# A shortened routing chain and a rebuilt VectorE order in the first expert of a one-core decoder layer

## The diff under test

The mask is computed in two parts: tiles 0 to 4 while tile 7 is projected, tiles 5 to 7 behind the last norm. Ranks within a group come from one comparison of all pairs, a mask, a difference and a sum. The norm folds its last operations and works in halves. On GpSimd the gather of expert 2 stands ahead of the scatters. On VectorE in expert 0 the weight pieces come first; the numbers of the table's rows, the gates and the second rows stand behind them, the gates (`row_gates(0)`, which the first scatter waits for) after the turn of expert 1's rows.

```diff
@@ -128,6 +128,7 @@
 LNQ_IN = 16 * 2 * NQ
 
 SKIP0 = NT - 3
+ROUTE_PARTS = ((0, NT - 3), (NT - 3, NT))
 STATS_DVE = (0, 1, 3, 6)
 STATS_ACT = (2, 4, 5, 7)
@@ -708,13 +711,13 @@
             first_gather(0)
             pool.wait_ge(S["xgB_in"], 16)
             first_gather(1)
-            scatter(0)
-            scatter(1)
             pool.wait_ge(S["xBt_ok"], 1)
             pool.wait_ge(S["xTt_ok"], 1)
             pool.wait_ge(S["xgB_in"], 32)
             pool.wait_ge(S["xg_in"], 16 * (NB - 1))
             first_gather(2)
+            scatter(0)
+            scatter(1)
 
             def add_first(b):
@@ -1128,89 +1131,138 @@
...
+                if i >= 2:
+                    turn_x1(i - 2)
+                    pe.wait_ge(S["res_ok"], 2 * (i - 2) + 1)
+                out_half(i, 0, range(NK // 2))
+                if i == NT - 1:
+                    sum_groups(NT - 4)
+                out_half(i, 0, range(NK // 2, NK))
+                if i >= 2:
+                    pe.wait_ge(S["res_ok"], 2 * (i - 2) + 2)
+                out_half(i, 1, range(NK))
...
+            turn_x1(NT - 2)
+            pe.wait_ge(S["tokc_ok"], 13 + NQ)
+            pe.wait_ge(S["res_ok"], 2 * NT - 2)
+            pe.wait_ge(S["mask_ok"], 1)
+
+            def positions(part):
+
+                t0, t1 = ROUTE_PARTS[part]
+                if part == 0:
+                    pe.matmul(posb[:, :, :], zb[:, 0:P], zb[:, 0:(NT + 1) * NE], start=True, stop=False, skip_group_check=True)
+                pe.matmul(posb[:, t0:t1, :], trib[:, :], rmb[:, t0:t1, :], start=False, stop=False, skip_group_check=True)
+                for j in range(t0, t1):
+                    last = pe.matmul(posb[:, j + 1:, :], oneb[:, :], rmb[:, j:j + 1, :].to_broadcast([P, NT - j, NE]),
+                                     start=False, stop=(j == NT - 1), skip_group_check=True)
+                last.then_inc(S["pos_ps"], 1)
+
+            positions(0)
+            sum_groups(NT - 3)
+            spin(3, pp[1][:, 0:GLA_W])
+            for half in range(2):
+                logits(NT - 2, half)
+            turn_x1(NT - 1)
+            sum_groups(NT - 2)
+            spin(3, pp[1][:, 0:GLA_W])
+            for half in range(2):
+                logits(NT - 1, half)
+            spin(3, pp[1][:, 0:GLA_W])
             sum_groups(NT - 1)
 
-            pe.wait_ge(S["x1t_ev"], NT)
-            spin(34)
-            pe.wait_ge(S["tokc_ok"], 13 + NQ)
-            pe.wait_ge(S["mask_ok"], 1)
-            pe.matmul(po[:, 0:NT * NE], trib[:, :], rmb[:, :, :], start=True, stop=False, skip_group_check=True)
-            for j in range(NT):
-                last = pe.matmul(po[:, (j + 1) * NE:(NT + 1) * NE], oneb[:, :], rmb[:, j:j + 1, :].to_broadcast([P, NT - j, NE]),
...
+            def first_tokens(part):
+
+                t0, t1 = ROUTE_PARTS[part]
+                pe.wait_ge(S["oneh_ok"], 2 * part + 1)
+                spare_tokens(0, t0, t1)
+                pe.wait_ge(S["oneh_ok"], 2 * part + 2)
+                whole_tokens(0, t0, t1)
 
             pe.wait_ge(S["idb_ok"], 1)
+            first_tokens(0)
+            spin(19)
+            pe.wait_ge(S["mask_ok"], 2)
+            positions(1)
+            spin(6)
+            first_tokens(1)
@@ -1312,29 +1366,32 @@
             def pe_block(b, nxt, buf=0, nbuf=0):
                 if first_block(b):
                     pe.wait_ge(S["selm_ok"], 3 * NQ + 2)
+                    spare_gu(b, range(0, 1))
                     spread_slots(1)
-                    spare_gu(b, range(0, 2))
+                    spare_gu(b, range(1, 2))
                     first_transposes()
                     spare_gu(b, range(2, NF))
+                    pe.wait_ge(S["xTl_ok"], 1)
                 else:
                     spare_gu(b)
-                pe.wait_ge(S["xTl_ok"], b + 2)
+                    pe.wait_ge(S["xTl_ok"], b + 2)
                 rows_gu(b, 0)
-                if first_block(b):
-                    slot_tokens(2)
-                    slot_gates(2)
                 pe.wait_ge(S["hB_ok"], b + 1)
                 pe.transpose(pz[1][:, 2 * P:3 * P], hB[:, :], ident[:, :]).then_inc(S["hTB_ps"], 1)
                 rows_gu(b, 1)
                 if first_block(b):
-                    spread_slots(2)
+                    slot_tokens(2)
 
                 spare_y(b, range(0, 2))
                 pe.wait_ge(S["hA_ok"], b + 1)
                 for f in range(NF):
                     last = pe.transpose(gA[:, f * P:(f + 1) * P], hA[:, f * P:(f + 1) * P], ident[:, :])
                 last.then_inc(S["hTA_ps"], 1)
+                if first_block(b):
+                    spread_slots(2)
                 spare_y(b, range(2, NF))
+                if first_block(b):
+                    slot_gates(2)
 
                 if first_block(b):
                     pe.wait_ge(S["first_ok"], 6)
@@ -1616,39 +1673,52 @@
...
-
-            exps(0, NT - 1)
+                    x1_turned(i - 2, [(0, NK, 2)])
+                if i == NT - 1:
+                    act.wait_ge(S["mixl_ok"], NT)
+                    exps(0)
+                if i >= 2:
+                    x1_blocked(i - 2)
+                if i == NT - 1:
+                    act.wait_ge(S["ob_ps"], 2 * NT)
+                    piece_hi(0, 0)
+                    groups_out(NT - 3)
+                act.wait_ge(S["bn_ok"], 4 * i + 4)
+                act.activation(rst[:, 0:1], rst[:, 0:1], ACT.Ln).then_inc(S["lrs_ok"], 1)
+                act.wait_ge(S["lrs_ok"], 2 * i + 1)
+                act.activation(rst[:, 1:2], rst[:, 0:1], ACT.Exp, scale=-0.5).then_inc(S["lrs_ok"], 1)
+            act.wait_ge(S["lgm_ps"], NT - 2)
+            x1_turned(NT - 2, [(0, NK, 2)])
+            x1_blocked(NT - 2)
+            groups_out(NT - 2)
+            act.wait_ge(S["lgm_ps"], NT - 1)
+            x1_turned(NT - 1, [(0, NK // 2, 1), (NK // 2, NK, 2)])
+            x1_blocked(NT - 1)
             groups_out(NT - 1)
-            exps(NT - 1, NT)
-            x1_blocked(NT - 1)
-            for p in range(2, NPIECE):
+            exps(1)
+            for p in range(1, NPIECE):
                 piece_hi(0, p)
@@ -2038,44 +2082,103 @@
...
+            def route_mask(part):
+
+                t0, t1 = ROUTE_PARTS[part]
+                n = t1 - t0
...
                 dve.wait_ge(S["rexp_ok"], part + 1)
...
+                link(dve.tensor_tensor(sel, by_group(rs[:, t0:t1, :]), by_group(bc(rb[:, :], n)), ALU.add))
+                dve.tensor_tensor(pair[:, :, :, 0:3], sel[:, :, :, 0:3], sel[:, :, :, 1:4], ALU.add).then_inc(S["route_step"], 1)
+                dve.tensor_tensor(pair[:, :, :, 3:5], sel[:, :, :, 0:2], sel[:, :, :, 2:4], ALU.add).then_inc(S["route_step"], 1)
+                step[0] += 2
+                link(dve.tensor_tensor(pair[:, :, :, 5:6], sel[:, :, :, 0:1], sel[:, :, :, 3:4], ALU.add))
+                link(dve.tensor_reduce(sums, pair, AX.X, ALU.max))
+
+                link(dve.tensor_tensor(rge[:, groups, :, :], rows.unsqueeze(2).to_broadcast([P, m, EPG, EPG]),
+                                       rows.unsqueeze(3).to_broadcast([P, m, EPG, EPG]), ALU.is_ge))
+                link(dve.tensor_tensor(rge[:, groups, :, :], rge[:, groups, :, :],
+                                       rlow[:, :, :].unsqueeze(1).to_broadcast([P, m, EPG, EPG]), ALU.mult))
+                link(dve.tensor_tensor(rdif[:, groups, :, :], rge[:, groups, :, :], rge[:, groups, :, :].rearrange("p n a b -> p n b a"),
+                                       ALU.subtract))
+                link(dve.tensor_reduce(rord[:, t0:t1, :, :].rearrange("p i g j -> p (i g) j"), rdif[:, groups, :, :], AX.X, ALU.add))
+                dve.tensor_tensor(rgk[:, t0:t1, :], rord[:, t0:t1, NGRP, :], bc(rtop[:, 0, :], n), ALU.is_equal).then_inc(S["route_step"], 1)
+                step[0] += 1
+                link(dve.tensor_tensor(rek[:, t0:t1, :, :], rord[:, t0:t1, 0:NGRP, :],
+                                       rtop[:, 1, :].unsqueeze(1).unsqueeze(1).to_broadcast([P, n, NGRP, EPG]), ALU.is_lt))
+                best = rgk[:, t0:t1, :].unsqueeze(3).to_broadcast([P, n, NGRP, EPG])
+                dve.tensor_tensor(by_group(rmb[:, t0:t1, :]), rek[:, t0:t1, :, :], best, ALU.mult).then_inc(S["mask_ok"], 1)
+                link(dve.tensor_tensor(by_group(rmask[:, t0:t1, :]), rek[:, t0:t1, :, :], best, ALU.mult))
...
+            def first_keys(part):
+
+                t0, t1 = ROUTE_PARTS[part]
+                dve.wait_ge(S["pos_ps"], part + 1)
+                link(dve.scalar_tensor_tensor(skey[:, 0, t0:t1], posb[:, t0:t1, 0], 1.0, rmask[:, t0:t1, 0], ALU.add, ALU.mult))
+                slot_hits(0, 0, t0, t1)
+                slot_hits(0, 1, t0, t1)
+
+            for i in range(NT):
+                if i + 1 < NT:
+                    mix_lo(i + 1)
+                if i == NT - 1:
+                    dve.wait_ge(S["gsum_ok"], 6 + 2 + EPG - 1)
+                    dve.wait_ge(S["tokc_ok"], 13 + NQ)
```

(256 more changed lines are left out.)

127 lines of the change are left out of this document (30 added, 97 removed).

## The computation

```python
x = layer_norm(ALPHA * x + mix, ln1_g[l], ln1_b[l])
ffn = grouped_moe(x, router_w, router_bias, w1[l], w3[l], w2[l])
x = layer_norm(ALPHA * x + ffn, ln2_g[l], ln2_b[l])
...
scores = jax.nn.sigmoid((t @ router_w).astype(jnp.float32))
sel = scores + router_bias.astype(jnp.float32)
grp = sel.reshape(T, N_GROUPS, EXPERTS_PER_GROUP)
grp_score = jnp.sum(lax.top_k(grp, 2)[0], axis=-1)
_, top_group = lax.top_k(grp_score, 1)
...
masked_sel = jnp.where(expert_mask, sel, -jnp.inf)
_, top_idx = lax.top_k(masked_sel, TOP_K)
top_w = jnp.take_along_axis(scores, top_idx, axis=1)
top_w = top_w / jnp.sum(top_w, axis=-1, keepdims=True)
...
for e in range(N_EXPERTS):
    h = jax.nn.silu(t @ w1[e]) * (t @ w3[e])
    y = y + gate[:, e:e + 1] * (h @ w2[e])
```

## Baseline

| what | value |
|---|---|
| median of 3 runs | 959.28 us (958.55 to 962.02) |
| the profiled execution's own time | 959.35 us |
| its span | 957.7 us |
| PE busy | 907.1 us, 95% |
| DVE busy | 630.0 us, 66% |
| ACT busy | 482.1 us, 50% |
| POOL busy | 281.8 us, 29% |
| PE busy from 527 to 539, to 551, and from 551 to 575 us | 10.53 of 12.00, 11.66 of 12.00, 20.10 of 24.00 us |
| PE busy from 650 to 900 us | 250.00 of 250.00 us |
| first matmul of expert 1, 2, 3 | 580.90, 604.63, 627.72 us |

### Profiler output for the unedited kernel

The page is one execution under the profiler, slowest core; times in us unless marked ns, Lnnn a source line. Parts: engine busy times, 40 slices in busy tenths (PEclk is TensorE's granted clock), DMA queues, the critical chain, the costliest instruction groups (busy, mean ns, idle before and its releaser), DMA issues.

```text
span 957.7 us, 16841 instructions
## 1 busy us (share of the span) xinstructions
PE 907.1 (95%) x6272; PEld 704.8 (74%) x6272; DVE 630.0 (66%) x833; ACT 482.1 (50%) x756; POOL 281.8 (29%) x250
## 2 busy tenths in 40 slices
PE   9999999999999999979999989999999999999970
PEld 7788999897777777758888667677777777777750
DVE  4211732666564665686655898888888888888785
ACT  3221532225564464662222616666666666666683
POOL 3000000000000000022000078666666666666334
PEclk9999999999999999999999999999999999999995
DMA  9301111001010030028632279999999999999973
GB/s 263 72 23 44 45 45 44 1 1 45 23 44 23 23 78 28 17 92 322 255 132 110 89 213 267 331 352 352 328 334 328 334 335 326 323 321 330 341 268 149
DMA packets 102140, 168.90 MB, mean 176 GB/s; under 512 B 24949, under 2 KB 48685, under 8 KB 102080
## 3 DMA queue, kind: packets, MB, share of 16 engines
q1 hardware_dynamic: 88720, 143.74, 43.7%
q0 software_dynamic: 10320, 23.18, 10.1%
q10 hardware_dynamic: 3040, 1.19, 0.5%
HBM read 143.81 MB, written 24.54 MB: 176 GB/s over the span
## 4 chain that ended last, share of the span: by engine, by line
PE 85%; DVE 6%; ACT 3%; DMA 3%; issue 2%; POOL 1%; SPq 0%; POOLq 0%; DVEq 0%; ACTq 0%
PE bank L896 11%; PE bank L898 11%; PE bank L897 11%; PE pz L896 7%; PE pz L897 7%; PE pz L898 7%; PE pz L1252 5%; PE bank L1356 3%; PE pz L1012 3%; PE pz L1279 3%; PE bank L1350 3%; PE bank L1357 3%; PE bank L1090 3%; PE bank L1106 2%; POOL slot_tokens L688 1%
## 5 line engine op out<-in xcount | busy, mean ns | idle before, releaser
L2014 DVE TENSOR_TENSOR el<-er,eh 128x1024 fp32r<-128x1024 f32 x192 | 223.9, 1219 | 29.9 <-ACT eh L1603 29.8
L1603 ACT ACTIVATE eh<-er 128x1024 fp32r<-128x1024 f32 x192 | 189.8, 1050 | 7.7 <-PE pz L898 7.7
L635 POOL MEMSET rw<- 128x128 f32 x1 | 0.2, 207 | 415.1 <-DVE mix L1938 415.1
L1945 DVE TENSOR_TENSOR_SCAN Qs<-Qs,own 128x128 f32<-128x128 f32 (+7 forms) x48 | 65.0, 1354 | 69.7 <-ACT Qs L1490 69.7
L896 PE MATMUL bank<-xT_hi,w_hi 128*128 128x512 f32 (+1 forms) x264 | 106.1, 402 | 1.9 <-DVE xT_lo L1830 1.9
L896 PE MATMUL pz<-eh,xh 128*128 128x512 f32 x256 | 102.8, 402 | 1.1 <-DVE xl L2035 1.1
L898 PE MATMUL bank<-xT_hi,w_lo 128*128 128x512 f32 (+1 forms) x264 | 102.4, 388 | 0.0
L897 PE MATMUL bank<-xT_lo,w_hi 128*128 128x512 f32 (+1 forms) x264 | 101.9, 386 | 0.0
L897 PE MATMUL pz<-el,xh 128*128 128x512 f32 x256 | 99.9, 390 | 0.0
L898 PE MATMUL pz<-eh,xl 128*128 128x512 f32 x256 | 99.8, 390 | 0.0
L762 POOL DMA_INDIRECT xg<-x_scratch,tabQ x52 | 82.3, 1582 | 15.8 <-issue 15.8
(11 more groups left out here) (358 smaller groups left out, 1830.1 us busy)
## 6 DMA issues: line engine op xcount, KB each, us to landing
er<-in_w_dram SPq DMA_DIRECT2D x192, 512.0 KB, 7.6
w_raw<-in_w_in_dram SPq DMA_DIRECT2D x21, 512.0 KB, 3.8
x_row<-in_x_dram SPq DMA_DIRECT2D x8, 512.0 KB, 8.9
xres<-in_x_dram SPq DMA_DIRECT2D x8, 512.0 KB, 5.7
sum_scratch<-x SPq DMA_DIRECT2D x8, 512.0 KB, 4.0
x_scratch<-x1p SPq DMA_DIRECT2D x8, 512.0 KB, 2.6
cx<-sum_scratch SPq DMA_DIRECT2D x8, 512.0 KB, 7.6
out_dram<-cx SPq DMA_DIRECT2D x5, 512.0 KB, 3.0
```

The lines of the kernel that those rows point to most:

```text
L1603: act.activation(eh[:, p, :], er[:, p, :], ACT.Copy).then_inc(S["eh_ok"], 1)
L1945: dve.tensor_tensor_scan(Qs[:, h, 0:W][:, ::-1], Qs[:, h, 0:W][:, ::-1], own1[:, T - W:][:, ::-1], 0.0, ALU.mult, ALU.max).then_inc(S["sca ...
L2014: dve.tensor_tensor(el[:, p, :], er[:, p, :], eh[:, p, :].bitcast(F32), ALU.subtract).then_inc(S["el_ok"], 1)
```

## Forecast, written ahead of the run

No single engine bounds the changed stretch: TensorE waits for routing and expert 0's rows, and is never idle from about 650 us. A 7 to 8 us gain is spent, plus 1.8 us at expert 3, giving 961 us, range 950 to 968.

## Timing with the edit

New time over old: 1.0105, so slower.

The changed kernel took 968.98 us (median of 7 runs, 967.33 to 973.22) against 959.5 us for the kernel before (7 runs). The ratio is 1.0105, 95% interval 1.0089 to 1.0121, so about 1% more; the medians lie 9.5 us apart. The profiled execution took 972.12 us, 3.1 us above the median of its kernel, and its span was 970.3 us; that of before took 959.35 us, with a span of 957.7 us. So the two traces lie 12.6 us apart in span, 3 us more than the medians do.

The account below looks back on a forecast made before the run.

Parts of the forecast that it names:

- the gain at the front: Expert 1 would start near 573.5 us instead of 580.90, a gain of 7 to 8 us.
- a late table: Scatters end near 601 us, so expert 3 starts near 629.5 instead of 627.72: gain spent, and 1.8 us more.
- The mask chain behind the last score: Mask work after the last score: estimated at 3.6 us instead of 5.4, with five tiles hoisted and fewer links.
- The last score: Behind the last norm: the shorter norm and earlier score give about 2.7 us.
- Expert 0's transposes: The transposes, which wait for the gather, would start near 549 us instead of 553.73.
- the weight pieces: Inside expert 0: putting weight pieces first removes about 3 us of waits.
- the length of the scatters: Sixteen scatters on GpSimd, 27.2 us before, would run from near 574 us to near 601.
- the steps behind the table: After the scatters land, the table's read and index take 8.2 us; expert 3's gather then starts near 613 us.
- the forecast's way to the other side: Scatters at about 1.3 us each, expert 3's rows landing near 616 us; most front gain survives, about 952 us.
- its 11 us: Expert 3's gather would start near 613 us and land near 624.
- the landing of the last scatter: Scatters must land before the table is read; estimated at 4 us.
- a small net loss: Whole kernel: expert 3 1.8 us later, about 961 us; chance of slower by over 0.5% was 0.27.

## Looking back

### Why the prediction failed, though its mechanism was right

**The main cause, outright.** The changed kernel is about 1% slower because expert 3's tokens come too late, and they do so because the table that names them is filled too late. GpSimd works in program order and now issues expert 2's gather before the sixteen scatters that fill the table. That gather's indices come from VectorE inside expert 0, so GpSimd stood idle for 14.29 us, to 568.00 us, and the scatters ran from 576.14 to 603.31 us instead of from 557.86 to 584.72. The table is read only when they have landed, so expert 3's tokens reached VectorE at 632.37 us, after VectorE had stood idle for 14.91 us; the low half of expert 2's activations stood behind them in VectorE's order, and TensorE waited 12.9 us for it. With half of the scatters left out (the later experts then ran the same instructions on padding rows), expert 3 started 15.35 us earlier, counted from the end of the output projection, and the kernel took 957.54 us. With the table's rows computed early on VectorE in both cases, scatters behind the gather gave 972.64 us and scatters ahead of it 958.94 us. With the rows late, as in the changed kernel, scatters ahead of the gather gave 979.61 us (one run), as they then waited 22.57 us and held expert 2's gather. So the new order on GpSimd is the better one for late rows, and the worse one for early rows: the loss goes only when both moves are taken back.

**Right in direction, too large in size: the gain at the front, which does not reach the end.** The prediction said that the shorter chain and the piece order win 7 to 8 us at expert 1, and that a late table spends them. The mask chain behind the last score took 4.1 us (534.66 to 538.77) against 5.4 before; 3.6 was forecast. The last score came 2.2 us earlier; 2.7 was forecast. Expert 0's transposes started at 550.27 us, 549 forecast, 553.73 before. (The terms of the forecast add up to 5.5 us here, and it took 4.7 of them; measured are 3.5.) The indices for those transposes were ready 6.3 us earlier (541.58 for 547.88 us), but behind them stood GpSimd's issues, one of which took 1.91 us instead of 0.96, and the landing. From the transposes to expert 1 the weight pieces won 1.8 us more, not the 2.7 taken. So expert 1 started 5.23 us earlier, not 7.4. The 2.2 us missing at expert 1 are not the miss at the end, as expert 3 waited for the table and not for expert 1.

**Right: the length of the scatters and the steps behind the table.** From the first issue to the end of the last they took 26.9 us before and 27.2 after (27 forecast), about 1.7 us each; the forecast's way to the other side, 1.3 us each, did not come. From the table's read to expert 3's gather it was 8.34 us (8.2 forecast), and from that gather to the turn of its rows 10.97 us (11 forecast). That last figure was partly luck: the forecast names no row for its 11 us, and the one such stretch with a wait at its end in the kernel before, expert 2's, took 13.89 us (585.02 to 598.91), as GpSimd's issues in it were longer.

**Wrong in size: the landing of the last scatter.** The prediction allowed 4 us between the last scatter and the table's read. This is the step that failed: it was 9.75 us (603.31 to 613.06), 5.75 us of the miss. The kernel before showed no wait for it: there expert 2's gather lay between the two, and 9.17 us had passed (584.72 to 593.89) when the table was read without waiting. That only bounded its landing from above, and nothing in it spoke for 4 us. One row of GpSimd there, whose releaser is inferred from events, even names the scatters' arrival just before 592.66 us, 7.9 us after the last of them:

```profile
592.66 1.23 POOL L705 DMA_INDIRECT xg<-x_scratch,firstQ  x1 [0.30 <-DMA slot_tokens<-tokg,rows_u]
```

So 8 to 9 us was the number to take. The transfers in the changed kernel from 588 to 603 us, by queue (packets, MB, share of the 16 DMA engines) and by issue (KB each, median us from issue to landing):

```profile
q1 hardware_dynamic: 1818, 3.67, 99.1%
q0 software_dynamic: 278, 0.01, 1.4%
...
er<-in_w_dram SPq DMA_DIRECT2D x6, 512.0 KB, 14.4
slot_tokens<-tokg,rows_u POOLq DMA_INDIRECT x8, 10.1
```

The scatters' queue moves 0.01 MB, and they take 10.1 us to land (median) while the weight loads on the other queue fill the engines (99.1%) and take 14.4 us themselves. That the loads make the landing long is argued and not shown, as no run has scatters without them. The traces go along with it: where the weight queue took 62 to 80% of the engines the medians were 6.8 to 8.1 us (three stretches of three kernels), and where it took 91% and more they were 8.3 to 9.5 (four stretches of the same kernels). The Trainium skill, page "DMA: Bandwidth & Descriptors", section "Anatomy of one DMA — SWDGE (gpsimd) path", gives about 2.0 us of fixed cost for a DMA issued by GpSimd, most of it the receipt of the write. The trace does not agree here, under that traffic: 10.1 us is five times as much, and the measurement decides.

**Left out of the sum: the clock behind the wait.** The forecast let VectorE hold expert 2's low half for some 10 us (613.5 to 624), and put nothing for what TensorE loses behind such a wait. (VectorE was ready at 617.46 us and held it to 632.37.) From the turn of expert 3's rows to expert 3's first matmul it allowed 5.5 us; the same steps took 5.72 us one expert earlier in the kernel before (598.91 to 604.63), and here 8.10 us (632.37 to 640.47), 2.4 us more. The stretch behind the wait, with busy time, instructions and clock of each engine in the order PE, PEld, DVE, ACT, POOL, clock, share of DMA, GB/s:

```profile
634.20:639.10 4.90, 4.85 (x11) 3.80 (x12) 2.70 (x3) 1.46 (x2) 3.05 (x4) 0.50 0.94 211
```

The granted clock was 0.50, the 1.2 GHz level, after 12.89 us without a matmul, and four matmuls of 512 columns took 2.08 us instead of 1.07 one expert earlier. From 639.10 to 650 us it was 0.99 again. With the rows early and the scatters still behind the gather (a wait of 14.4 us) the same steps took 8.61 us, with the scatters ahead and the rows late (18.7 us) 8.04 us, both with a granted clock of 0.50 behind the wait; with both moves taken back (1.4 us) they took 5.75 us at a clock of 1.00. The Trainium skill, page "TensorE: Matmul & The Clock Gate", section "What's actually happening", says that the throttled state is the default and that activity releases it. The trace agrees: 0.50 behind the idle 12.89 us, and 0.99 once TensorE had worked again.

**The sum.** Expert 3 was forecast at 629.5 us and started at 640.47, 11 us later: the scatters began 2.1 us later than thought (576.14 for 574, as the gather ahead of them went out at 568.00 and not at 566), their landing took 5.75 us more, the smaller steps about 0.7, the clock 2.4. The forecast of 961 us plus these 11 is 972, and the profiled execution took 972.12 us. The median is 968.98 us; what the other runs had in less time than the profiled one no trace shows. The direction of a small net loss was right and its size was not: +1.8 us forecast, +9.5 measured by the medians, outside the range of 950 to 968. And the direction was held loosely: slower by over 0.5% had the smallest of the three chances, 0.27.

**A cost that did not count here.** VectorE's new order puts the second rows and the slot factors between expert 1's weight pieces, and expert 1 went from 23.73 to 26.01 us; with the numbers of the table's rows early it was 23.95. In the changed kernel this costs nothing, as expert 2 waits for the table anyway, and taking the late numbers back alone gave no time back (972.64 us).

### What to carry to other kernels

An engine that issues transfers in program order is a queue with its own critical path: before moving a wait to its head, add up what stands behind the wait, to the last consumer, and compare it with the time when that consumer wants it. Do so even when the engine is busy for only 29% of the span, as GpSimd is here. Work that can run in the idle time of that queue (here the scatters, once their rows exist) belongs ahead of the entry that must wait. A landing time that was hidden before is only bounded by the old trace: take the bound, not a guess below it, and leave room above it (9.17 us was the bound here, 9.75 came). And where a forecast holds a wait of TensorE like these (12.9 to 18.7 us), look up in the rows what the clock costs behind it: here 2.3 to 2.9 us.

### What was not expected of the hardware

A scatter of 128 rows of 8 bytes took long to land beside bulk loads: from the end of the last scatter's issue to the table's read, which waited for it, it was 9.75 us in the changed kernel, 7.52 with eight scatters, 8.29 with the rows early, and 8.79 with the scatters ahead of a gather and the rows late. The issue itself took from 0.97 to 2.02 us for the same shape; in the changed kernel six of sixteen took 0.97 to 0.99 us and five 1.96 to 2.02. What sets the length was not tried.
